# Delta-rule chunks: the products with r and the turned b, k and v move from a chunk's first step to its second, third and fourth

## What was changed

The RR products (32 instructions) move to step 2 behind the W0 turn, the turned b and k (32) to step 3 behind W1, the turned v (16) to step 4 behind Z1. The mask of RR moves on VectorE to step 2, the copy of v to step 4, ScalarE's copy of b and k to step 3. The turned b and k now use quarter 1 and v uses quarter 3, and the tables that number the semaphores follow.

```diff
--- before.py
+++ after.py
@@ -808,9 +808,9 @@
         w_banks = (mp[:, :, :], gp[:, :, :, :].rearrange("p a b c -> p (a b) c"))
         NCH = NP // CH
         STEPS, EVERY, AHEAD = 14, 8, 3
-        BY_PE = ("AB", "RR", "bk", "v", "W0", "W1", "Z1", "W2", "Z2", "W3", "Z3", "W4", "Z4", "W5", "Z5", "rhs", "sol", "out", "new")
-        BY_ACT = ("bk", "W1", "W2", "W3", "W4", "W5", "rhs", "sol")
-        BY_DVE = ("AB", "A0", "MT", "v", "RR", "M", "A1", "A2", "U1", "A3", "U2", "A4", "U3", "A5", "U4", "U5", "dS", "o", "S")
+        BY_PE = ("AB", "W0", "RR", "W1", "bk", "Z1", "v", "W2", "Z2", "W3", "Z3", "W4", "Z4", "W5", "Z5", "rhs", "sol", "out", "new")
+        BY_ACT = ("W1", "bk", "W2", "W3", "W4", "W5", "rhs", "sol")
+        BY_DVE = ("AB", "A0", "MT", "M", "A1", "RR", "A2", "U1", "v", "A3", "U2", "A4", "U3", "A5", "U4", "U5", "dS", "o", "S")
         GATES, SCALED = ("in", "iv"), ("kk", "b", "k", "rd", "bc", "kc", "end")
 
         def nth(table, i, what):
@@ -865,13 +865,13 @@
                     act.dma_start(O["wkv_s"], cs_N).then_inc(S("mix_stored"), 16)
                 if step == 1 and i == 1:
                     act.wait_ge(S("mix_stored"), 32)
-                if step == 1:
-                    act.wait_ge(products, nth(BY_PE, i, "bk"))
-                    nc.scalar.activation(w_nat[z][:, 0:2, :, :], quarter(z, 0), ACT.Copy).then_inc(copies, 1)
                 for l in range(1, LEVELS):
                     if step == 2 * l + 1:
                         act.wait_ge(products, nth(BY_PE, i, f"W{l}"))
                         nc.scalar.activation(w_W[z], quarter(z, 0, 0), ACT.Copy).then_inc(copies, 1)
+                    if step == 3 and l == 1:
+                        act.wait_ge(products, nth(BY_PE, i, "bk"))
+                        nc.scalar.activation(w_nat[z][:, 0:2, :, :], quarter(z, 1), ACT.Copy).then_inc(copies, 1)
                 if step == 12:
                     act.wait_ge(products, nth(BY_PE, i, "rhs"))
                     nc.scalar.activation(w_Y[z], quarter(z, 1, 0), ACT.Copy).then_inc(copies, 1)
@@ -964,17 +964,12 @@
                         pe.wait_ge(updates, nth(BY_DVE, i - 2, "S"))
                     eight(z, 2, 0, x_b, x_kk)
                     eight(z, 2, 1, x_k, x_kk).then_inc(products, 1)
+                if step == 2:
+                    pe.wait_ge(updates, nth(BY_DVE, i, "A0"))
+                    turn(z, 0, 0, w_Al[z]).then_inc(products, 1)
                     pe.wait_ge(S("wkv_scaled"), i * len(SCALED) + SCALED.index("rd") + 1)
                     eight(z, 3, 0, x_b, r_d)
                     eight(z, 3, 1, x_k, r_d).then_inc(products, 1)
-                    pe.wait_ge(S("wkv_scaled"), i * len(SCALED) + SCALED.index("kc") + 1)
-                    turn(z, 0, 0, x_bc)
-                    turn(z, 0, 1, x_kc).then_inc(products, 1)
-                    turn(z, 1, 0, c_v[:, :, ts]).then_inc(products, 1)
-                if step == 2:
-                    pe.wait_ge(updates, nth(BY_DVE, i, "A0"))
-                    pe.wait_ge(copies, nth(BY_ACT, i, "bk"))
-                    turn(z, 0, 0, w_Al[z]).then_inc(products, 1)
                 for l in range(1, LEVELS):
                     if step == 2 * l + 1:
                         pe.wait_ge(updates, nth(BY_DVE, i, "A1" if l == 1 else f"U{l - 1}"))
@@ -984,6 +979,13 @@
                         if l < LEVELS - 1:
                             eight(z, 2, 0, x_MT, w_W[z])
                         eight(z, 2, 1, w_W[z], x_MT).then_inc(products, 1)
+                if step == 3:
+                    pe.wait_ge(S("wkv_scaled"), i * len(SCALED) + SCALED.index("kc") + 1)
+                    turn(z, 1, 0, x_bc)
+                    turn(z, 1, 1, x_kc).then_inc(products, 1)
+                if step == 4:
+                    pe.wait_ge(updates, nth(BY_DVE, i, "RR"))
+                    turn(z, 3, 0, c_v[:, :, ts]).then_inc(products, 1)
                 if step == 12:
                     pe.wait_ge(updates, nth(BY_DVE, i, "v"))
                     pe.wait_ge(S("wkv_start") if i == 0 else S(f"wkv_updates{1 - z}"), 1 if i == 0 else nth(BY_DVE, i - 1, "S"))
@@ -1021,6 +1023,7 @@
                     spread(1, c_a)
                 if step == 6 and i < GT:
                     pe.wait_ge(S("c_rk"), i + 1)
+                    pe.wait_ge(S(f"wkv_updates{z}"), nth(BY_DVE, i, "v"))
                     for n, (c0, c1) in enumerate(two_halves):
                         last = nc.tensor.matmul(w_banks[z][:, 1 + 2 * n, 0:H2], blk[:, :], c_lo[:, 0, c0:c1], start=True, stop=True)
                     last.then_inc(S("c_rks"), 1)
@@ -1153,14 +1156,13 @@
                     level(0)
                     dve.wait_ge(updates, nth(BY_DVE, i, "A0"))
                     V.tensor_tensor(x_MT, eyes, w_Al[z], ALU.subtract).then_inc(updates, 1)
-                    dve.wait_ge(products, nth(BY_PE, i, "v"))
-                    V.tensor_copy(w_nat[z][:, 2, :, :], quarter(z, 1, 0)).then_inc(updates, 1)
-                    V.tensor_tensor(RR, quarter(z, 3), both(m_le[:, :]), ALU.mult).then_inc(updates, 1)
                 if step == 2:
                     dve.wait_ge(products, nth(BY_PE, i, "W0"))
                     V.tensor_tensor(x_M, eyes, quarter(z, 0, 0), ALU.subtract).then_inc(updates, 1)
                     dve.wait_ge(updates, nth(BY_DVE, i, "MT"))
                     level(1)
+                    dve.wait_ge(products, nth(BY_PE, i, "RR"))
+                    V.tensor_tensor(RR, quarter(z, 3), both(m_le[:, :]), ALU.mult).then_inc(updates, 1)
                 for l in range(1, LEVELS):
                     if step == 2 * l + 1 and l < LEVELS - 1:
                         dve.wait_ge(products, nth(BY_PE, i, f"W{l}"))
@@ -1173,6 +1175,9 @@
                         else:
                             dve.wait_ge(updates, nth(BY_DVE, i, f"U{l - 1}"))
                             V.tensor_tensor(x_MT, x_MT, quarter(z, 2, 1), ALU.subtract).then_inc(updates, 1)
+                if step == 4:
+                    dve.wait_ge(products, nth(BY_PE, i, "v"))
+                    V.tensor_copy(w_nat[z][:, 2, :, :], quarter(z, 3, 0)).then_inc(updates, 1)
                 if step == 13:
                     dve.wait_ge(S("wkv_scaled"), (i + 1) * len(SCALED))
                     if i:
```

## What the kernel has to compute

```python
def wkv7_scan(S0, r, w, k, v, kk, a):
    def step(S, inp):
        r_t, w_t, k_t, v_t, kk_t, a_t = inp
        sa = jnp.einsum('bhij,bhj->bhi', S, -kk_t)
        S = S * w_t[:, :, None, :] + sa[..., None] * (kk_t * a_t)[:, :, None, :] + v_t[..., None] * k_t[:, :, None, :]
        return S, jnp.einsum('bhij,bhj->bhi', S, r_t)
    ...
    S, out = lax.scan(step, S0, (tm(r), tm(w), tm(k), tm(v), tm(kk), tm(a)))
```

## Baseline

| | |
|---|---|
| time before, median of 3 runs | 3267.49 us (3262.93 to 3269.02) |
| profiled execution, its own time | 3260.78 us |
| its span | 3258.6 us |
| granted TensorE clock, mean | 0.988 of full speed |
| TensorE busy | 3142.6 us (96%) |
| VectorE busy | 1112.8 us (34%) |
| ScalarE busy | 811.8 us (25%) |
| the chunk loop, first product to last state | 892.4 to 1059.7 us of the span |

### One profiled run, no edit

How to read it: one execution, slowest core, us unless ns; L and a number is a source line. 1 busy time by engine, 2 the same in 40 slices (tenths; PEclk the granted TensorE clock), 3 DMA queues, 4 the chain that set the end, 5 groups by cost and what they waited for, 6 DMA issues and landing times.

```text
span 3258.6 us, 63715 instructions
## 1 busy us (share of the span) xinstructions
PE 3142.6 (96%) x29084; PEld 3075.6 (94%) x29084; DVE 1112.8 (34%) x1397; ACT 811.8 (25%) x1003; POOL 1249.1 (38%) x516
## 2 busy tenths in 40 slices
PE   8999999999888799999899999999999999999997
PEld 8999989999877799888799999999999999999997
DVE  6417964435865523112323212111121212111123
ACT  5432122223111323111223212222222212122221
POOL 6864433333200244222244444444444444444442
PEclk9999999999999999999999999999999999999998
DMA  7663424222200223565522222222222222222222
GB/s 270 215 185 92 104 85 131 86 93 92 99 16 3 100 91 131 175 206 193 191 91 91 91 93 96 91 91 91 92 96 92 91 91 92 95 93 91 91 92 79
DMA packets 146205, 357.60 MB, mean 110 GB/s; under 512 B 22928, under 2 KB 73360, under 8 KB 143632
## 3 DMA queue, kind: packets, MB, share of 16 engines
q1 hardware_dynamic: 111488, 317.53, 29.5%
q10 hardware_dynamic: 34448, 35.99, 3.5%
HBM read 332.34 MB, written 21.13 MB: 108 GB/s over the span
## 4 chain that ended last, share of the span: by engine, by line
PE 89%; DVE 7%; DMA 1%; issue 1%; ACT 1%; ACTq 0%; SPq 0%; DVEq 0%
PE gp L1545 80%; DVE work L340 2%; PE gp L941 1%; PE mp L941 1%; PE mp L1335 1%; PE gp L1594 1%; PE mp L1318 1%; DMA work<-in_cache_k 1%; DVE work L1172 1%; PE mp L1366 0%; PE mp L1347 0%; DVE work L1219 0%; DVE work L2017 0%; PE mp L1605 0%; DMA work<-in_cache_v 0%
## 5 line engine op out<-in xcount | busy, mean ns | idle before, releaser
L1525 POOL TENSOR_TENSOR lo<-raw,hi 128x1024 fp32r<-128x1024 f32 x512 | 1248.9, 2443 | 1967.0 <-ACT hi L1677 1946.1
L1545 PE MATMUL gp<-xh,hi 128*128 128x260 f32 x5120 | 1456.3, 284 | 13.2 <-DVE xl L1872 11.8
L1545 PE MATMUL gp<-xh,lo 128*128 128x260 f32 x5120 | 1448.1, 283 | 0.0
L1545 PE MATMUL gp<-xl,hi 128*128 128x260 f32 x5120 | 1443.6, 282 | 0.0
L1677 ACT ACTIVATE hi<-raw 128x1024 fp32r<-128x1024 f32 x516 | 545.9, 1059 | 2072.2 <-PE gp L1545 1974.5
L1545 PEld LDWEIGHTS gp<-xh,hi 128*128 128x128 f32 x5120 | 965.2, 189 | 25.4 <-issue 19.9
L1545 PEld LDWEIGHTS gp<-xl,hi 128*128 128x128 f32 x5120 | 964.3, 188 | 0.7
L1545 PEld LDWEIGHTS gp<-xh,lo 128*128 128x128 f32 x5120 | 964.4, 188 | 0.0
L1545 PE MATMUL gp<-uh,lo 128*128 128x260 f32 x2048 | 578.7, 283 | 0.0
L1545 PE MATMUL gp<-uh,hi 128*128 128x260 f32 x2048 | 578.3, 282 | 0.0
L1545 PE MATMUL gp<-ul,hi 128*128 128x260 f32 x2048 | 576.6, 282 | 0.0
(11 more groups left out here) (332 smaller groups left out, 2073.2 us busy)
## 6 DMA issues: line engine op xcount, KB each, us to landing
raw<-in_w_up SPq DMA_DIRECT2D x128, 512.0 KB, 3.2
raw<-in_w_down SPq DMA_DIRECT2D x128, 512.0 KB, 3.2
raw<-in_w_in SPq DMA_DIRECT2D x100, 512.0 KB, 3.3
raw<-in_w_k SPq DMA_DIRECT2D x32, 512.0 KB, 4.4
raw<-in_w_v SPq DMA_DIRECT2D x32, 512.0 KB, 3.8
raw<-in_w_out SPq DMA_DIRECT2D x32, 512.0 KB, 3.3
raw<-in_w_q SPq DMA_DIRECT2D x32, 512.0 KB, 5.5
work<-in_cache_k SPq DMA_DIRECT2D x32, 512.0 KB, 7.0
```

The costliest lines, as they stand in the source:

```text
L1525: nc.gpsimd.tensor_tensor(lo[:, s, :], raw[:, s, :], hi[:, s, :].bitcast(F32), ALU.subtract).then_inc(lo_ready, 1)
L1545: last = nc.tensor.matmul(gp[:, par, h, 0:c1 - c0], w, m[:, c0:c1], start=a, stop=b)
```

## A guess before measuring

The chunk loop was taken to set the end, with TensorE near its limit. Savings of 2.8 us (four periods), 3.3 (three lower-clock periods) and 1.2 (first chunk) sum to 7.3 us, giving 3260.2 us, between 3254.5 and 3265.5.

## Timing with the edit

About level: a run takes 0.24% less time than it did.

| | before | after |
|---|---|---|
| time, median of 9 runs each | 3262.93 us (3259.81 to 3269.45) | 3255.27 us (3250.78 to 3259.54) |
| ratio, 95% interval | | 0.9976 [0.9967, 0.9985] |
| profiled execution, its own time | 3260.78 us | 3257.02 us |
| its span; mean granted clock | 3258.6 us; 0.988 | 3254.9 us; 0.987 |
| first mask of AB to last state, in the profiled execution | 894.45 to 1059.69: 165.24 us | 898.23 to 1054.58: 156.35 us |

The change makes the kernel faster by 7.7 us by the medians; the interval of the ratio is 4.9 to 10.8 us.

The account below looks back on a forecast made before the run.

Parts of the forecast that it names:

- The update comes 1.7 us earlier, the rest is given back, Z1 0.7 us earlier: Chunk loop: previous chunk's update can start about 1.7 us earlier; 80 instructions return in three later steps; Z1 at about 1001.8.
- 0.7 us per period: Chunk loop, four periods at the higher clock: Z1's earlier start saves 0.7 us in each, 2.8 us together.
- 1.1 us in each of the three periods with the lower clock: First step's burst runs at half speed there; less of it ahead of the update saves 1.1 us each, 3.3 together.
- 1.2 us in the first chunk, 2.3 that go less 1.1 that come back: 80 half-clock instructions leave the place ahead of the spread, 2.3 us; 1.1 return as VectorE work in later steps.
- The slow side: Thinner TensorE work lowers the clock: some 2 us in each of seven periods, 14 us less 7 gained, 3274 us; slower 0.05.

## Afterwards

### Why the prediction was right, and where its steps missed

**The outcome.** The kernel went from 3262.93 to 3255.27 us, ratio 0.9976 [0.9967, 0.9985]; 7.7 us faster. The forecast was 3260.2 us from 3267.49, 7.3 us faster, with a range of 3254.5 to 3265.5 us. The direction and the size hold, but the size came in part by luck: the order alone gives 4.9 us by the traces, and what adds up to 7.7 is not settled.

**The main cause.** The older chunk's inverse is a chain over three engines, and the 32 RR products of the younger chunk stood in it. Before, TensorE worked through AB, RR and the turns between W4 and Z4 of the older chunk, the products W and Z of its level 4; Z4 started 3.78 us behind W4, and after the change it starts 1.45 us behind it. With RR behind W0 Z4 comes sooner, and RR fills the time in which TensorE would wait for the update. Moving only RR and its mask brought the period at full clock from 18.21 to 17.67 us, which is all that the full change brings; moving only the turned b, k and v brought 18.12. The period counts seven times. When both kernels carried redundant products that kept the clock of these periods at full, the stretch from the second chunk's mask of AB to the last state was 138.30 us in the old order and 134.58 in the new, 3.7 us less. With the 1.2 us of the first chunk (below) the order gives 4.9 us at equal clock.

**"The update comes 1.7 us earlier, the rest is given back, Z1 0.7 us earlier": this held.** The update moved from 4.94 to 3.19 us behind W4, 1.75 us earlier, and Z1 from 8.29 to 7.58, 0.71 us earlier. The 160 instructions from the W0 product to Z1 took the 4.7 us of the forecast as well (993.63 to 998.34). The step named only the MT subtraction and the pair behind it on VectorE, though. With only VectorE's mask and copy moved the period stayed at 18.21 us: VectorE was idle for 1.66 us ahead of the update, until Z4, which stood behind TensorE's burst, had been made. The update still started 4.93 us behind W4. The two waits ended at nearly the same moment, and taking away VectorE's alone gave nothing.

**"0.7 us per period": mis-sized, 0.54 us.** The moved turn of v stands between Z1 and the older chunk's solve and is 16 instructions long. ScalarE's copy of the solve therefore ended at 1000.84, behind the end of W2, and the output products waited for it. They had begun 2.38 us behind Z1 before (1004.91 behind 1002.53) and began 2.55 us behind it after (1000.89 behind 998.34). Those 0.17 us are the difference between 0.71 and 0.54. The run with only RR and its mask moved bears this out: Z1 came 0.55 us earlier, nothing was lost behind it, and its period is 17.67 us too. Moving the turns as well brought Z1 forward by another 0.16 us, and v's new place cost 0.17, so in a full-clock period without a bonus it gained nothing.

**"1.1 us in each of the three periods with the lower clock": the failed step.** It took the clock of one execution, 0.92 in all three, for a property of the kernel. Profiled again, the unchanged kernel had 0.95, 0.97 and 1.00 from mask to mask (19.60, 19.46 and 18.79 us; the first time 20.15, 20.24 and 19.57 us), and the changed one 0.94, 1.00 and 1.00 the first time and 0.92, 1.00 and 0.94 the second. At full clock the order gives 0.47 to 0.55 us there too (18.72, 18.80 and 18.79 us against 18.25 in the pair with redundant products), 1.6 us for the three and not 3.3. What a fall costs on top came and went with the execution: over two profiles of each kernel the three stretches lost 3.7 and 1.5 us in the old order and 0.6 and 1.9 in the new.

**"1.2 us in the first chunk, 2.3 that go less 1.1 that come back": this held where the clock was alike.** The loop begins at half clock, as each profile shows. When the 80 instructions left their place ahead of the spread (128 instructions at the end of the first chunk's first step), the spread moved into the half-clock stretch: it took 5.20 us in the changed kernel, 3.73 before. So what went was not the time of the 80 at half clock but that of 80 at full clock, 2.3 us at 0.029 us each. In the first profile of the old order and the second of the new the half clock lasted 5.8 and 5.7 us from the first product, and W0 came 2.36 us earlier. The later steps, where the 32 RR products (0.95 us) now stand ahead of W1 and the mask of RR in VectorE's list, gave 1.19 us back, and 1.17 us were left. In the pair with redundant products the stretch from the first mask to the second does not show this, 21.20 us in the old order and 21.31 in the new: there the half clock lasted 3.05 us in the old order and 5.90 in the new. Another profile of the same old order with redundant products, in which it lasted 4.6 us, took 21.96 us.

**What makes up the rest.** The order explains 4.9 of 7.7 us. What is left, 2.8 us, is not settled and not clear of noise, as the interval of the gain (4.9 to 10.8 us) begins at 4.9. The falls of the granted clock are its likeliest source. For it: in the two profiles of each kernel the loop took 165.2 and 160.9 us before, 156.4 and 157.7 after, on average 6.0 us less, 1.1 more than the order gives; and the kernel before with redundant products alone, 48 instructions more in each bonus period and 144 in its first chunk, ran 6.2 us faster (2.9 to 9.5). Those products leave the order as it is, so the falls of the clock cost the old order some microseconds on average. Against it as a full account: both kernels lose to the clock, and with redundant products in both the times still differ by 3.4 us by the medians and 6.9 by the ratios, too uncertain to split the gain. At the same mean granted clock over the whole execution the kernels differ by about 6 us: at 0.988 the kernel before took 3259.1 to 3261.6 us (four executions) and the changed one 3255.15 (one), at 0.987 it took 3260.54 to 3263.38 (three) against a median of 3254.7 (six). That mean is rounded, though, and the executions are few. The stretches outside the loop vary too: over the five profiles in which TensorE kept the old order, the first product came between 892.44 and 897.80, and from the last state to the end of the span it took 2196.7 to 2200.7 us. How often the clock falls in either kernel's loop was not counted over many executions.

**The slow side.** The forecast named as the rival that thinner TensorE work would let the clock fall in all seven periods, 3274 us. It did not happen: in both profiles of the changed kernel the last two full stretches ran at 1.00, the one ahead of them at 0.97 or more, and at most two of three bonus periods were below 0.95.

The Trainium skill's page "TensorE: Matmul & The Clock Gate", section "What's actually happening", says that the clock is gated to half or full speed by how busy TensorE has been recently. The traces agree: a stretch of about a microsecond shows 0.50 or 1.00 here unless the clock changes in it, and filling the waits of steps 7 and 8 held the bonus periods at 1.00.

The same page, section "A second HAM failure mode: psum-queue depth-cycling", tells of a bf16 kernel in which TensorE idles for short moments between groups of matmuls, often enough for the clock to swing between its two levels. The traces agree that the clock can fall with only short waits just ahead: in the kernel before the wait ahead of the fall in the second and third bonus period was 1.15 us (ahead of the W4 at 935.35 and at 955.70), and the clock fell in periods in which TensorE was busy for 18.1 of 20.3 us. Ahead of the first fall the wait was 2.05 us (W4 at 915.01), and behind another of 1.15 us (W4 at 976.03) the clock stayed at 1.00.

### What to carry to other kernels

When two chains share an in-order engine, place bulk work where that engine waits for one of them and not behind the instruction that starts the wait; and look for a second wait that ends at nearly the same moment, since moving only one side (here VectorE's mask) can give nothing. Price a clock that is below full in one profile as a chance and not as a property of the kernel: profile twice, take lengths at full clock for the sum, and widen the range by the rest. Follow the moved work to its new place: 16 instructions there cost 0.17 of 0.71 us. Compare a first stretch that begins at half clock only between profiles in which the half clock lasted as long.

### What was not expected of the hardware

- The fall of the clock does not repeat from execution to execution of the same kernel, while lengths at full clock repeat within 0.01 us (18.21, 18.79; 17.67, 18.25). One fall cost 0.6 to 1.5 us in its period.
- Redundant TensorE work can shorten a kernel: with 48 instructions more in each of its three bonus periods, and 144 in its first chunk, the kernel before took 0.9981 [0.9971, 0.9991] of its time.
- The stretch ahead of the loop also follows the clock. In the profile of before, TensorE ran at a mean clock of 0.95 from 883.0 to 888.5 and the loop's first product came at 892.44; in that of the changed kernel 127 of the products there took 6.73 us and the first product of the loop came at 896.22. In the second profile of the kernel before TensorE ran at 0.50 there, and the first product came at 897.80. As the unchanged kernel alone varies by 5.4 us here, the 3.8 us by which the loop began later need no cause in the change.

The profile of the kernel before, 883.0 to 888.5, and that of its second profile over the same products:

```profile
883.00:888.50 5.50, 5.41 (x177) 5.41 (x176) 3.64 (x2) 0.00 (x0) 0.00 (x0) 0.95 0.02 6
```

```profile
884.56:894.30 9.74, 9.74 (x178) 9.72 (x178) 4.58 (x2) 0.00 (x0) 0.00 (x0) 0.50 0.02 3
```
